# Attention output transposed by the transfers' crossbar instead of by TensorE, in a hybrid encoder layer

## The edit

The eight transposes on TensorE and their eight copies are gone. Once all four heads of a block of 512 tokens are in `yb`, SyncE issues four transposing transfers of 128x512 from `yb` into `yT[:, 4:8, :]`, 16 in all; those of the last block stand behind the loads of `xr` 13 to 15 and ahead of the stores in its queue. The head norm's weight is loaded as a row broadcast to 128 partitions. VectorE multiplies by the normaliser and by this row in four instructions for a super-round, in the place of one GpSimd instruction, and before the last super-round's residuals as well. The output tiles use four accumulators of two PSUM banks in turn.

```diff
@@ prog_pe @@
-        def yb_transpose(pi):
...
-            for tl in range(2):
-                for hh in range(4):
-                    ins = pe.transpose(PBb[:, b, (tl * 4 + hh) * 128:(tl * 4 + hh + 1) * 128],
-                                       yb[:, pi * 2 + tl, hh * 128:(hh + 1) * 128], identb[:])
-            ins.then_inc(s_ybt, 1)
-
         for g in range(NG_ITERS):
             if g + 2 < NG_ITERS:
                 scores(g + 2)
             pv(g)
-            if g in (NG_ITERS - 5, NG_ITERS - 3):
-                yb_transpose((g - NG_ITERS + 5) // 2)
 
         def out_tile(t):
-            acc, a = (PB, 2) if t % 3 == 2 else (PA, t % 3 * 2)
-            if t < 4:
-                pe.wait_ge(s_yd, t // 2 + 1)
-            else:
-                pe.wait_ge(s_ybe, t // 2 - 1)
+            acc, a = (PB if t % 4 >= 2 else PA), t % 2 * 2
+            pe.wait_ge(d_yq[t // 4], 64)
             if t == 0:
                 pe.wait_ge(d_wout, 16)
                 pe.wait_ge(s_e, NG_ITERS)
-            if t == 2:
-                pe.wait_ge(s_dr, 160)
-            if t >= 3:
-                pe.wait_ge(s_res, t - 2)
+            if t in (2, 3):
+                pe.wait_ge(s_dr, 145 + 5 * t)
+            if t >= 4:
+                pe.wait_ge(s_res, t - 3)
...
         for t in range(NT):
             out_tile(t)
-            if t + 2 < 8:
-                yb_transpose(t + 2)
@@ prog_act @@
-        def yb_copy(pi):
-            act.wait_ge(s_ybt, pi + 1)
-            act.activation(out=yT[:, 4:8, pi * 256:(pi + 1) * 256].rearrange("p h (t i) -> p t h i", t=2),
-                           in_=PBb[:, pi % 2, :].rearrange("p (t h i) -> p t h i", t=2, h=4), func=AF.Copy,
-                           scale=small[:, HG:HG + 1]).then_inc(s_ybe, 1)
...
@@ prog_dve @@
+        def head_norm(sr):
+            rb = sr % 2
+            dve.wait_ge(s_hrs, 2 * sr + 2)
+            for i in range(4):
+                ins = dve.scalar_tensor_tensor(out=at_o[:, rb, i, :], in0=at_o[:, rb, i, :],
+                                               scalar=small[:, RSA + 4 * rb + i:RSA + 4 * rb + i + 1], in1=hgB[:],
+                                               op0=ALU.mult, op1=ALU.mult)
+            ins.then_inc(s_nrm, 1)
+
         dve.wait_ge(s_sil, NGR)
         for r in range(32):
             drain(r)
             if r % 2 == 1:
                 square_sum(r // 2)
-            if r == 30:
-                for pi in range(2):
...
+            if r % 2 == 1:
+                head_norm(r // 2)
@@ prog_pool, tail(sr) @@
-            pool.wait_ge(s_hrs, 2 * sr + 2)
-            pool.tensor_tensor(out=at_o[:, rb, :, :], in0=at_o[:, rb, :, :],
-                               in1=small[:, RSA + 4 * rb:RSA + 4 * rb + 4].unsqueeze(2).to_broadcast([128, 4, 128]),
-                               op=ALU.mult).then_inc(s_tail, 1)
-            pool.wait_ge(s_tail, 2 * sr + 1)
+            pool.wait_ge(s_nrm, sr + 1)
             pool.tensor_tensor(out=yb[:, qc * 4:(qc + 1) * 4, h * 128:(h + 1) * 128], in0=at_o[:, rb, :, :],
                                in1=Gt[:, qc * 4:(qc + 1) * 4, h * 128:(h + 1) * 128], op=ALU.mult).then_inc(s_tail, 1)
@@ prog_sp @@
+                         (hgB[:], hng.partition_broadcast(128)), (lam4[:, 0, :], lq1.partition_broadcast(128)),
...
         sp.dma_start(out=fgB[:], in_=fin_g.partition_broadcast(128)).then_inc(d_fg, 16)
+        def transpose_yb(qc):
+            sp.wait_ge(s_tail, 13 + qc)
+            for t in range(4 * qc, 4 * qc + 4):
+                sp.dma_start_transpose(out=yT[:, 4:8, t * 128:(t + 1) * 128], in_=yb[:, t, :]).then_inc(d_yq[qc], 16)
+
+        for qc in range(3):
+            transpose_yb(qc)
         sp.wait_ge(s_sc, NG_ITERS)
         for t in range(13, NT):
             load_xr(t, d_xq[t - 13])
+        transpose_yb(3)
         for t in range(NT - 1):
             sp.wait_ge(s_out, t + 1)
```

More of the change, by code:

```diff
@@ L47, in build @@
     cols = din("cols", [128, 64])
+    hng = din("hng", [1, 128])
     taps = din("taps", [128, NGR * NBL * NPH])
@@ L69, in build @@
     wtab, _ = sb("wtab", [128, NGR, NBL * NPH], F32)
+    hgB, _ = sb("hgB", [128, 128], F32)
     lam4, _ = sb("lam4", [128, 4, 64], F32)
@@ L130, in build @@
     d_xq = [sem("d_xq%d" % i) for i in range(3)]
-    s_xtp, s_pj, s_cm, s_sm, s_pw, s_sc, s_pv, s_ybt, s_po = [
-        sem("pe_" + n) for n in ("xtp", "proj", "conv", "stat", "pw", "score", "pv", "ybt", "po")]
-    s_rms, s_lam, s_th, s_sga, s_v, s_csq, s_g, s_la, s_sil, s_e, s_ybe, s_f = [
+    s_xtp, s_pj, s_cm, s_sm, s_pw, s_sc, s_pv, s_po = [
+        sem("pe_" + n) for n in ("xtp", "proj", "conv", "stat", "pw", "score", "pv", "po")]
+    s_rms, s_lam, s_th, s_sga, s_v, s_csq, s_g, s_la, s_sil, s_e, s_f = [
         sem("act_" + n) for n in ("rms", "lam", "tanh", "sga", "v", "csq", "gate", "lnstat", "silu", "exp",
-                                  "ybe", "fin")]
+                                  "fin")]
     s_cst, s_xn, s_hT, s_u, s_t1, s_t2, s_wc, s_cv, s_lv, s_npd, s_ya, s_dr, s_red, s_res, s_out = [
@@ L139, in build @@
     s_fl, s_hb, s_fg = sem("act_finlast"), sem("dve_halfbias"), sem("dve_gain")
-    s_yd = sem("dve_ybe")
+    s_nrm = sem("dve_headnorm")
+    d_yq = [sem("d_yq%d" % i) for i in range(4)]
     s_mem, s_rs, s_add, s_cb, s_sq, s_hrs, s_tail = [
@@ L151, in build @@
     SS5, LN5, RS5 = 96, 112, 128
-    HG = 150
     MS1, MHALF = 160, 176
     SSH = 184
-    NG, CB, LG, LB, BP, HG0 = 0, 8, 24, 40, 56, 60
+    NG, CB, LG, LB, BP = 0, 8, 24, 40, 56
     xv = x.rearrange("(b p j) d -> j b p d", j=NPH, p=128)
@@ L231, in prog_pe @@
                 fm_group(80 + 2 * m + e, 2, m // 4 * 2 + e, m % 4)
-        pe.wait_ge(d_const, 16 * 7)
+        pe.wait_ge(d_const, 16 * 8)
         def conv(g):
@@ L475, in prog_act @@
             fin(t)
-            if t + 2 < 8:
-                yb_copy(t + 2)
         fin_last()
@@ L503, in prog_dve @@
         evacuate_hT(NT - 1)
-        dve.tensor_scalar(out=small[:, HG:HG + 1], in0=colv[:, HG0:HG0 + 1], scalar1=1.0 - LAM_INIT, scalar2=None,
-                          op0=ALU.mult).then_inc(s_cst, 1)
-        dve.wait_ge(d_const, 16 * 7)
+        dve.wait_ge(d_const, 16 * 8)
+        dve.tensor_scalar(out=hgB[:], in0=hgB[:], scalar1=1.0 - LAM_INIT, scalar2=None, op0=ALU.mult).then_inc(s_cst, 1)
         dve.tensor_tensor(out=lam4[:, 0, :], in0=lam4[:, 0, :], in1=lam4[:, 1, :], op=ALU.mult)
@@ L593, in drain @@
             if hh == 0 and sr >= 2:
-                dve.wait_ge(s_tail, 2 * (sr - 1))
+                dve.wait_ge(s_tail, sr - 1)
             dve.reciprocal(out=zr, in_=Ov[:, :, :, 128]).then_inc(s_dr, 1)
@@ L617, in prog_dve @@
                 square_sum(r // 2)
-            if r == 30:
-                for pi in range(2):
[L620 to L623, removed]
+            if r % 2 == 1:
+                head_norm(r // 2)
         def acc_of(t):
-            return PB[:, 2:4, :] if t % 3 == 2 else PA[:, t % 3 * 2:t % 3 * 2 + 2, :]
+            return (PB if t % 4 >= 2 else PA)[:, t % 2 * 2:t % 2 * 2 + 2, :]
         def residual(t):
@@ L758, in prog_sp @@
                          (wtab[:], taps.rearrange("p (g b) -> p g b", g=NGR)),
-                         (lam4[:, 0, :], lq1.partition_broadcast(128)),
+                         (hgB[:], hng.partition_broadcast(128)), (lam4[:, 0, :], lq1.partition_broadcast(128)),
                          (lam4[:, 1, :], lk1.partition_broadcast(128)), (lam4[:, 2, :], lq2.partition_broadcast(128)),
@@ L872 @@
     cols[:, 56:60] = f(b_pw).reshape(4, 128).T
-    cols[:, 60] = f(head_norm_g).reshape(128)
     shared = {
@@ L883 @@
         "cols": cols,
+        "hng": f(head_norm_g).reshape(1, 128),
         "taps": _tap_layout(f(conv_w)),
```

## The program it belongs to

```python
def diff_attention_branch(q, k, v, lq1, lk1, lq2, lk2, head_g, lam_init):
    ...
        w = jax.nn.softmax(s1, axis=-1) - lam * jax.nn.softmax(s2, axis=-1)
        return jnp.einsum("bhqk,bhke->bhqe", w.astype(v.dtype), v)
    ...
    o = rmsnorm(o, head_g) * jnp.asarray(1.0 - lam_init, dtype=o.dtype)
    return o.reshape(b, s, ATTN_WIDTH)

def reference(x, ...):
        h = rmsnorm(x, norm_g[l])
        p = jnp.einsum("bsd,de->bse", h, w_in[l])
        ...
        y_a = conformer_conv_branch(...) * jax.nn.silu(a_gate)
        y_b = diff_attention_branch(...) * jax.nn.silu(b_gate)
        y = jnp.concatenate([y_a, y_b], axis=-1)
        x = x + jnp.einsum("bse,ed->bsd", y, w_out[l])
    return rmsnorm(x, final_norm_g)
```

## Baseline

| what | value |
|---|---|
| median of 3 runs | 583.89 us (583.59 to 584.41) |
| the profiled execution's own time | 583.41 us |
| its span on the slowest core | 582.0 us |
| cores, spans | 578.5 to 582.0 us |
| TensorE (PE) busy in the span | 548.8 us, 94% |
| ScalarE (ACT) busy | 352.7 us, 61% |
| VectorE (DVE) busy | 243.8 us, 42% |
| GpSimd (POOL) busy | 168.8 us, 29% |
| chain that ended last, PE's share | 90% |
| first matmul of output tile 0 | 517.07 us from the span's start |
| granted TensorE clock in 340 to 570 us | 1.00 |

### One profiled run, no edit

The page is one execution under the profiler, slowest core; times in us unless marked ns, Lnnn a source line. Parts: engine busy times, 40 slices in busy tenths (PEclk is TensorE's granted clock), DMA queues, the critical chain, the costliest instruction groups (busy, mean ns, idle before and its releaser), DMA issues.

```text
span 582.0 us, 13021 instructions; the slowest of 8 cores (578.5 to 582.0 us)
## 1 busy us (share of the span) xinstructions
PE 548.8 (94%) x4817; PEld 300.4 (52%) x4848; DVE 243.8 (42%) x413; ACT 352.7 (61%) x467; POOL 168.8 (29%) x180
## 2 busy tenths in 40 slices
PE   0799999999999999999889999999999999999995
PEld 0355444444444444444556666666666666665442
DVE  1576211353357885696222222222222222246666
ACT  2464111221100032792979999999999999956544
POOL 2232000056666885000033333333232222220000
PEclk9999999999999999999999999999999999999998
DMA  8966936140308367006890000000000000032334
GB/s 162 289 237 107 220 90 114 38 85 1 74 0 172 86 90 89 0 1 208 179 250 20 3 1 3 2 1 3 2 2 3 1 3 2 1 111 110 144 145 180
DMA packets 16204, 46.99 MB, mean 81 GB/s; under 512 B 3216, under 2 KB 7312, under 8 KB 14864
## 3 DMA queue, kind: packets, MB, share of 16 engines
q1 hardware_dynamic: 12592, 34.56, 19.2%
q0 software_dynamic: 3264, 11.54, 13.0%
q10 hardware_dynamic: 288, 0.07, 0.1%
HBM read 43.01 MB, written 8.39 MB: 88 GB/s over the span
## 4 chain that ended last, share of the span: by engine, by line
PE 90%; DMA 3%; ACT 3%; issue 2%; DVE 1%; POOL 0%; SPq 0%; ACTq 0%; DVEq 0%; POOLq 0%
PE PB L313 24%; PE PA L194 24%; PE PA L295 15%; PE PA L201 9%; PE PA L365 6%; PE PB L239 5%; PE PB L365 3%; DMA xf<-x 3%; ACT Eb L434 2%; PE PA L282 1%; PE PB L282 1%; PE PB L171 1%; PE PB L339 1%; PE PB L245 1%; PE PB L247 0%
## 5 line engine op out<-in xcount | busy, mean ns | idle before, releaser
L434 ACT ACTIVATE Eb<-PA 128x1024 bf16<-128x1024 f32 x256 | 235.5, 1119 | 15.1 <-PE PA L295 14.9
L313 PE MATMUL PB<-Vg,Eb 128*128 128x129 bf16 x2048 | 160.5, 221 | 3.5 <-ACT Eb L434 2.1
L313 PEld LDWEIGHTS PB<-Vg,Eb 128*128 128x128 bf16 x2048 | 116.2, 98 | 57.3 <-issue 57.3
L194 PE MATMUL PA<-hT,wsl 128*128 128x512 bf16 x628 | 137.7, 379 | 0.6
L295 PE MATMUL PA<-QT,KT 64*128 64x256 bf16 x1024 | 100.8, 271 | 1.5 <-ACT Eb L434 1.1
L194 PEld LDWEIGHTS PA<-hT,wsl 128*128 128x128 bf16 x640 | 62.6, 98 | 75.5
L595 DVE RECIPROCAL small<-PB 128x4 f32<-128x4 f32 x32 | 5.9, 183 | 153.9 <-PE PB L313 149.9
L201 PE MATMUL PA<-wsl,hT 128*128 128x512 bf16 x241 | 57.3, 387 | 5.2 <-DMA wsl<-w_in 3.1
L725 POOL TENSOR_TENSOR at_t<-at_o 128x512 f32<-128x512 f32 x16 | 16.6, 1038 | 153.7 <-DVE at_o L603 153.7
L295 PEld LDWEIGHTS PA<-QT,KT 64*128 64x128 bf16 x1024 | 36.4, 93 | 29.9 <-issue 2.8
L411 ACT ACTIVATE csq<-cT 128x512 bf16<-128x512 f32 x16 | 10.1, 630 | 58.9 <-DVE cT L562 57.2
(11 more groups left out here) (94 smaller groups left out, 509.8 us busy)
## 6 DMA issues: line engine op xcount, KB each, us to landing
xf<-x SPq DMA_DIRECT2D x16, 512.0 KB, 20.4
xr<-x SPq DMA_DIRECT2D x16, 512.0 KB, 9.1
out<-xr SPq DMA_DIRECT2D x15, 512.0 KB, 2.6
wsl<-w_in POOLq DMA_DIRECT2D x7, 1024.0 KB, 12.0
u<-uT SPq DMA_DIRECT2D x32, 64.0 KB, 4.1
QT<-yt SPq DMA_DIRECT2D x16, 128.0 KB, 5.4
KT<-yt SPq DMA_DIRECT2D x16, 128.0 KB, 2.4
wpw<-w_pw POOLq DMA_DIRECT2D x4, 512.0 KB, 6.7
```

The source lines that it names most:

```text
L194: ins = pe.matmul(PA[:, g % 4, :], lhsT=wsl[:, slot, dt, col * 128:(col + 1) * 128], rhs=hT[:, dt, tc * 512:(tc + 1) * 512], start=(dt == ...
L313: ins = pe.matmul(PB[:, 2 * st + q2, j * 256:j * 256 + 129], lhsT=Eb[:, g % 3, j, kp * 256 + q2 * 128:kp * 256 + (q2 + 1) * 128], rhs=Vg[: ...
L434: act.activation(out=Eb[:, g % 3, :, :], in_=PA[:, 2 * (g % 2):2 * (g % 2) + 2, :], func=AF.Exp, scale=0.125).then_inc(s_e, 1)
```

## Expected

The prediction took TensorE's chain of waits through the attention loop and sixteen output tiles as the bound: 2.7 us among the tiles plus 0.3 us at the loop's end, 3.0 us less, gave 580.9 us, range 579.9 to 587.

## Timing with the edit

New time over old: 0.9944, so faster.

The kernel with the change took 581.06 us, the median of its four runs, against 584.15 us for the kernel before beside it; the ratio is 0.9944, with a 95% interval of 0.9923 to 0.9965. The gain is small, 0.56%, but its interval, 0.35 to 0.77%, excludes no gain at all. The profiled execution took 580.75 us, and its slowest core had a span of 579.7 us.

The account below looks back on a forecast made before the run.

Parts of the forecast that it names:

- the price of a transposing transfer: SyncE's crossbar transfers, no profile row: expected 2 to 3 us each if the sixteen run one after another.
- six groups of 0.45 us between the output tiles: Eight transposes on TensorE after each of the first tiles: 2.7 us among the tiles, all on the path.
- The two groups in the loop's last rounds: Two more transpose groups on TensorE, while ScalarE's exponentials end only at 516.26 us: counted as 0.3 us back.
- The copies: Copies that go away from ScalarE and VectorE: claimed to be off the path.
- VectorE's new multiplies: Four 128x128 multiplies per super-round on VectorE: 1.2 us, in the loop while it is idle.
- the first residual near 524 us: After the last round, put off by the multiplies; with four accumulators TensorE needs it only at tile 4, near 531 us.
- 34 us or more of room for each group: Groups of four: tokens ready at 480.7 us (first) and 524.6 us (last), wanted by tiles at about 517 and 558 us.
- a break-even of 4.8 us each: Sixteen transfers run one after another: (558 - 481) / 16 = 4.8 us each before TensorE waits.
- The prediction's way to the slower side: Transfers run one by one at 6 us each: last lands near 577 us, 19 us late, kernel about 600 us; slower overall 0.19.

## Looking back

### Why the prediction was right

The change took TensorE's transposes of the attention output away and had SyncE's transfers do them through the crossbar; it was forecast at 580.9 us, from 583.89 us, and took 581.06 us. The steps held where they were checked, but that the total agrees to 0.2 us is in part luck: one kernel's single runs lay up to 4 us apart, the 0.3 us for the loop's end was an estimate without a sum, and the price of a transposing transfer was a guess.

**The main cause: eight groups of transposes less on TensorE, which sets the end.** The sum counted six groups of 0.45 us between the output tiles, 2.7 us, all on the path. The output tiles took 57.5 to 57.8 us from their first to their last matmul before and 54.8 to 55.1 us after, on all eight cores: 2.7 us less, as summed, and nothing else filled the room. With the transposes put back on TensorE and the other parts kept (except the fourth accumulator), the stage was back at 57.5 to 57.8 us. That kernel took 585.8 us and the same kernel with the crossbar's transfers 582.7 us: 3.1 us, good to about 1 us, where the whole change measured 584.15 - 581.06 = 3.1 us.

**The two groups in the loop's last rounds.** They were put at 0.3 us together and not at 0.9, since ScalarE's exponentials hold the end of the loop. From VectorE's drain of the last round but one to the first matmul of tile 0, the kernel before needed 517.07 - 509.90 = 7.17 us and the kernel after 517.56 - 510.69 = 6.87 us. The first line is before, the second after:

```profile
509.90 0.18 DVE L595 RECIPROCAL small<-PB 128x4 f32<-128x4 f32 x1 [3.87 <-PE PB L313]
```

```profile
510.69 0.18 DVE L562 RECIPROCAL small<-PB 128x4 f32<-128x4 f32 x1 [1.12 <-PE PB L315]
```

The 0.3 us is there. The other cores show the same: 6.95 to 7.17 us before and 6.65 to 6.87 us after, and with the transposes put back 6.95 to 7.17 us again. In the kernel before TensorE waits for nothing in this stretch; in the kernel after it waits 0.3 us for ScalarE's last exponentials:

```profile
PE PB L315 <- ACT Eb L410: 0.3, 1, 0.3
```

The two terms together make 3.0 us.

**The copies.** The six copies of 1.1 us that ScalarE lost and the two of VectorE were called off the path. In the trace of the kernel before TensorE waits for no copy from 510 us to its last matmul, and the 2.7 us saved among the tiles are the six groups of transposes alone, so the copies held nothing up.

**VectorE's new multiplies.** They were put at 1.2 us for a super-round, with the first residual near 524 us and no wait of TensorE. They take 1.14 us, and the residual began at 523.81 us; TensorE waited for none. The prediction leaned on the fourth accumulator for this. That part was more careful than needed: with three accumulators the tiles again took 54.8 to 55.1 us. A wait for the first residual would then come at tile 3, 3 x 3.45 = 10.4 us after tile 0, and that residual had ended by then. So the fourth accumulator is worth nothing in this stage.

**The transfers.** No row had their price. The prediction gave them 34 us or more of room for each group (558 - 524.6 = 33.4 us for the last), a break-even of 4.8 us each and an estimate of 2 to 3 us, in which time to issue and time to land were one. SyncE issued one in 1.28 us, and it landed 2.4 us after its issue; as they overlap, a group of four is in place some 8 us after its start, and TensorE waited for none. With all sixteen left out the tiles took the same 54.8 to 55.1 us, so they were hidden there. The Trainium skill, in "VectorE: DVE Perf Modes", section "The three transpose paths", gives 1309 ns for the crossbar and 390 ns for TensorE for one 128x128 block of bf16. Multiplied up, that would be 5.2 us for four blocks on the crossbar, above the break-even, and 3.1 us for eight on TensorE (estimates from that table). The traces have four such blocks at 1.28 us of issue and 2.4 us to landing, and on TensorE eight in a row in 0.45 us, 56 ns for each. For a stream of blocks the measurements decide, and both paths are cheaper than the multiples of one block's time.

**The room, tested.** The prediction's way to the slower side was a price of 6 us for each tile's transfer: the last one near 577 us, 19 us late, and about 600 us for the kernel. With four transfers for a tile, three of them into spare memory, a tile came to 6.1 us; the last one let TensorE go on at 577.0 us, and the kernel took 603.9 us. So that way was real, and its reckoning came within 4 us. What it lacked was the lower clock: TensorE waited three times on the slowest core, 18.0 us in all, and after the waits of 6.62 and 8.96 us it ran at a granted clock of 0.50 (1.2 GHz) for a while, 4.6 us more. The break-even of 4.8 us itself was not tested closely: the runs stand at 1.28 us and at 6.1 us for a tile.

**What stays open.** The whole time of a kernel carries more spread than the change is worth from the parts ahead of the output tiles: from the first exponential to the last the eight cores of one execution needed 234.9 to 239.6 us before and 234.7 to 237.8 us after. The stage of the output tiles has no such spread, so the cause is read there. By totals the kernel with the change was 3.1 us faster than the kernel before, and its variant with three accumulators 584.96 - 582.7 = 2.3 us faster, measured at another time; both agree with 3.0 us within what the totals are good for. Whether the head norm's move costs up to a microsecond ahead of the output tiles is not settled: the kernel with it, and with the transposes on TensorE, had a ratio of 1.0011 to the kernel before (0.9994 to 1.0028).

### What to carry to other kernels

Where TensorE sets the end and stands in the chain without gaps, count the transposes that lie between its matmuls in the chain's own time, 0.45 us for eight here, and not in the records' mean of 219 ns for one; here transposing transfers with tens of microseconds of room took them off at no cost that the output tiles show. Work out that room for each group, from when its input is ready to when TensorE wants it, and the break-even price that follows. Keep well clear of that: on the slowest core waits of TensorE of 6.62 and 8.96 us cost here their own length and then 1.9 to 2.8 us at the lower clock behind them, while one of 2.45 us cost only its length. In the last iterations of a loop that another engine holds, expect only a part of such work to come back, 0.3 of 0.9 us here.

### What the runs showed of the hardware

A transposing transfer of 128x512 bf16 between two buffers costs SyncE 1.2 to 1.3 us to issue, more than the 0.5 us of a plain 512 KB load (three in 1.47 us), and single ones took up to 3.6 us. With issue behind issue the transfers overlapped, since one landed 2.4 us after its issue and the DMA engines were busy 0.46 of the time: the issue set the pace. What makes it that long is not shown. Sixteen of them beside the attention loop and the stores changed nothing in TensorE's stage. In the loop's first 20 us, while the loads of the residual input and the output weights run, TensorE stood still once for a time that the trace puts down to no other engine: 1.4 us on the slowest core before, 1.9 us after, and 4.4 us on the slowest core of the kernel without the transfers. The granted clock stayed at 1.00 behind the first; it was 0.63 in 292 to 296 us behind the second and 0.50 in 296 to 300 us behind the third. The longest wait of that last kernel's TensorE, 272 to 330 us (line, what it waited for, us, times, longest):

```profile
PE PB L315 <- issue: 4.4, 1, 4.4
```

It comes in kernels with and without the change, which is part of why their totals spread while the stage of the output tiles does not. Its cause was not looked for.
